# Gate tiles of the second block: one 512-column product with the high weights, evicted by two engines

## The chip, the cores and the metric

The program runs on one core of one Trainium2 chip. The metric is the device time of one execution in microseconds, as the median of several runs. The engines of the core are TensorE (matrix products into PSUM), VectorE, ScalarE, GpSimd and SyncE (which issues the loads of the weights). Each works through its own queue in order, and they wait for one another by counting semaphores.

## The reference

The program is a stack of two blocks of two layers each over 256 tokens of width 1024, in float32. The change touches the second block. One of its layers computes:

```python
h = rmsnorm(x, norm_mix)
proj = h @ w_in
qa, ka, va, qb, kb, vb, qc, kc, vc, gates = jnp.split(proj, points, axis=-1)
o_a = swa_sink_attention(...)         # sliding window, with sinks
o_b = stick_breaking_attention(...)
o_c = moba_attention(...)
g = jax.nn.sigmoid(gates.reshape(B, S, N_BRANCHES, D_MODEL) + b_gate.reshape(N_BRANCHES, D_MODEL))
merged = (g[:, :, 0] * (o_a @ w_branch[0])
          + g[:, :, 1] * (o_b @ w_branch[1])
          + g[:, :, 2] * (o_c @ w_branch[2]))
x = x + merged @ w_out
h = rmsnorm(x, norm_ffn)
u = causal_depthwise_conv(h @ w_up, conv_w, conv_b)
u_a, u_v = jnp.split(u, 2, axis=-1)
x = x + (jax.nn.silu(u_a) * u_v) @ w_down
```

`gates` is 3 x 1024 columns of `h @ w_in`, or 24 tiles of 128.

## The kernel before

Features lie on the 128 partitions and tokens on the free axis, so a product is a tile of 128 output features by 256 tokens, summed over 8 contraction steps of 128 (`KD`). To hold float32 accuracy each product is made of three in a faster format: weights and input are split into a high and a low part, and a step adds high weights times high input, low weights times high input, and high weights times low input. So a unit, which is one output tile, is 8 x 3 matmuls of 256 columns into one half of a PSUM bank.

The weights of every unit take the same way. SyncE loads 128 x 1024 values into one of four slots of `raw`, ScalarE writes their high part to `w_hi` (`split_ahead`, L946), VectorE subtracts it and writes the low part to `w_lo` (`split_ahead`, L1346). Both work three units ahead: in the tick of unit q they split the weights of unit q+3. ScalarE may write a slot only when the unit that read it is done (`acc_done`), and that is the unit just before, q-1.

In the second block the projection is one stretch of 48 units (the phase `fill`) behind 6 units of its own. Tile f of the projection is unit q = f - 6; the units 0 to 23 give queries, keys and values (`U2`), the units 24 to 47 the gate tiles (`gates`). `block2_items` lays the attention out by hand into ticks, one unit in each tick, and `IN_TICK` sets the order inside a tick: the values, weights, turns and scores of the attention first, then outputs and rotations, and the unit last. All engines walk the same list (`pe_attend`, `act_attend`, `dve_attend`), and each does its own part of an item. So in a tick VectorE's weight split stands behind its score and output work, and ScalarE's split and eviction stand behind its exponentials. Among the ticks of the gate units, 25, 29, 33 and 37 begin with scores of the third attention, 27, 31, 35 and 39 have its weights on VectorE, 28, 32, 36 and 40 its transposes, 29, 33, 37 and 41 its values; 24 and 26 have rotations with TensorE and VectorE work, 25 and 28 transposes of V. A sigmoid over 8 gate tiles stands on ScalarE in tick 42, a second in tick 44, and the third behind the last unit (tick 48).

The units use two banks in turn, `bank[q % 2]`. `pe_unit` waits until the low weights are there and until `acc_free` counts unit q-2 as evicted (L2634). After its last matmul it counts `acc_done`. ScalarE then evicts the tile (`act_unit`); for a gate tile it adds the bias on the way into `gates` (L1237), and counts `acc_free` itself. The sigmoid waits until `acc_free` has counted the tiles that it reads (`act_sigmoid`). Behind the attention the `branch` phase multiplies the three outputs and VectorE weighs them with the gates (L1711, L1713).

Elsewhere in the kernel there is a form with two products in a step already: `two_part` (L2283) multiplies the high weights with the high and the low input in one matmul of 512 columns into a whole bank, and the low weights with the high input in one of 256. The units that use it are evicted with two additions or a copy and an addition, for instance in the `residual` branch of `dve_gemm` (L1673 and L1680).

Of the kernel before, what the change touches and what calls it, by code (L numbers as in the profile page):

```python
# [34 lines left out]
F32R = mybir.dt.float32r  # L35
ALU = mybir.AluOpType
ACT = mybir.ActivationFunctionType
AX = mybir.AxisListType
P = 128
D = 1024  # L40
KD = D // P
S = 256
# [9 lines left out]
N_QKV = 30  # L52
N_GATE = 24
SWA_TILES = 6
# [69 lines left out]
def build_program(nc, x, c, ctx, c_ctx, w_mod, b_mod, norm_g, ffn_w_in, ffn_w_out, w_in, conv_w, pool_w,  # L124
# [3 lines left out]
    K = 1024  # L128
    base = 17 * K
    region = {}  # L130
# [7 lines left out]
    def fixed(name, shape, dt, offset):  # L138
        return nc.alloc_sbuf_tensor_at(name, shape, dt, offset=offset)
# [27 lines left out]

    X2 = fixed("X2", [P, KD, S], F32, region["x"] + 24 * K)
    gates = fixed("gates", [P, N_GATE, S], F32, region["x"])
    H2_hi = fixed("H2_hi", [P, KD, S], F32R, region["x"] + 32 * K)  # L170
    H2_lo = fixed("H2_lo", [P, KD, S], F32R, region["x"] + 40 * K)
    U2 = fixed("U2", [P, N_QKV, S], F32, region["g"])
    merged = fixed("merged", [P, KD, S], F32, region["g"] + 30 * K)
    T2 = fixed("T2", [P, KD, S], F32, region["g"] + 30 * K)
# [82 lines left out]
    def vec(name, index, n=1):  # L257
        i = vec_at[name] + index
        return vecs[:, bass.ds(i, n)] if not isinstance(i, int) else vecs[:, i:i + n]
# [8 lines left out]
    bank = [psum[:, b, :] for b in range(8)]  # L268
# [6 lines left out]
    def sem(name):  # L275
        return nc.alloc_semaphore(name)
# [16 lines left out]
    acc_free = sem("acc_free")  # L293
# [89 lines left out]
    rope_pool = sem("rope_pool")  # L383

    gate_done = sem("gate_done")
    k_swap_done = sem("k_swap_done")
    merge_step = sem("merge_step")
    final_mul = sem("final_mul")
# [135 lines left out]
    for layer in range(DEPTH):  # L524
# [17 lines left out]
        else:  # L542
# [3 lines left out]
        fill = gemm("fill", 12, KD, width, tile_source(w_in[layer], tiles), moving="h", dst="U", tiles=tiles,  # L546
                    widths=(512,) * 4 + (width,) * 8)
# [389 lines left out]
    def _(act):  # L937
# [284 lines left out]
        def act_unit(at_, q, part, parts, split=True):  # L1222

            ph = at_["fill"]
            if part == 0 and split:
                split_ahead(ph, q % 4, q // 4)
            if part == parts - 1:
                f = ph.more["tiles"][q]
                width = ph.more["widths"][q]
                src = bank[q % 2][:, 0:width]  # L1230
                act.wait_ge(acc_done, ph.start + q + 1)
                if at_["block"] == 1:
                    act.activation(U[:, f, 0:width], src, ACT.Copy).then_inc(acc_free, 1)
                elif f < N_QKV:
                    act.activation(U2[:, f, :], src, ACT.Copy).then_inc(acc_free, 1)  # L1235
                else:
                    act.activation(gates[:, f - N_QKV, :], src, ACT.Identity,  # L1237
                                   bias=vec("b_gate", at_["layer"] * N_GATE + f - N_QKV)).then_inc(acc_free, 1)

        def act_scores(j):  # L1240

# [96 lines left out]
    def _(dve):  # L1338
        def split_ahead(ph, u, i):

            t = ph.start + u + AHEAD + ph.stride * i
            slot = (ph.start + u + AHEAD) % SLOTS
            if isinstance(t, int) and t >= total:
                return
            dve.wait_ge(hi_done, t + 1)
            dve.tensor_tensor(w_lo[:, slot, :], raw[:, slot, :], w_hi[:, slot, :].bitcast(F32),  # L1346
                              ALU.subtract).then_inc(lo_done, 1)
# [490 lines left out]
        def dve_pooled(mx):  # L1838

            w = mx["streams"] * S  # L1840
            dve.wait_ge(mix_act, mx["act0"] + 2 + 2 * mx["streams"])
            src = U[:, 6:8, 0:w]
            dve.tensor_copy(U_r[:, 16:18, 0:w], src).then_inc(mix_split, 1)
            dve.wait_ge(mix_split, 2 * mx["layer"] + 1)
            dve.tensor_tensor(U_r[:, 18:20, 0:w], src, U_r[:, 16:18, 0:w].bitcast(F32), ALU.subtract).then_inc(mix_split, 1)
# [134 lines left out]
        def dve_sb_out(z):  # L1980
            dve_split_out(z, O_hi[:, 4 + z["pair"], :], O_lo[:, 4 + z["pair"], :])

        def dve_attend(at_):
            for what, arg in at_["items"]:
                if what == "unit":
                    q, part, parts = arg
                    if at_["streams"] == 2 and (q, part) == (1, 0):
                        dve_turn_v(at_, 0)
                    if part == 0:
                        split_ahead(at_["fill"], q % 4, q // 4)  # L1990
                elif what == "scores":
                    dve_scores(at_, arg)
                elif what == "weights":
                    dve_weights(arg)
                elif what == "out":
                    dve_out(arg)
                elif what == "bias":
                    dve_bias(at_, arg)
                elif what == "turn_v":
                    if at_["streams"] == 1 or arg > 0:  # L2000
                        dve_turn_v(at_, arg)
                elif what == "rope":
                    dve_rope(at_, arg)
                elif what == "rope_add":
                    dve_rope_add(at_, arg)
                elif what == "swap":
                    dve_swap(at_)
                elif what == "sb_scores":
                    dve_sb_scores(arg)
                elif what == "sb_log":  # L2010
                    dve_sb_log(arg)
                elif what == "sb_remain":
                    dve_sb_remain(arg)
                elif what == "sb_out":
                    dve_sb_out(arg)
                elif what == "conv_in":
                    dve_conv_in(at_["mixed"])
                elif what == "conv_out":
                    dve_conv_out(at_["mixed"])
                elif what == "pooled":  # L2020
                    dve_pooled(at_["mixed"])

        for kind, ph in plan:
            if kind == "tokens":
# [160 lines left out]
    def _(pe):  # L2185
# [440 lines left out]
        def pe_unit(at_, q, part, parts):  # L2626

            ph = at_["fill"]
            t = ph.start + q
            width = ph.more["widths"][q]  # L2630
            xh, xl = (H_hi, H_lo) if at_["block"] == 1 else (H2_hi, H2_lo)
            if part == 0:
                pe.wait_ge(lo_done, t + 1)
                pe.wait_ge(acc_free, ph.start + max(q - 1, 0))  # L2634
            for k in range(KD // parts * part, KD // parts * (part + 1)):
                if at_["block"] == 2 and q == 0:
                    pe.wait_ge(h_lo_done, at_["h0"] + k + 1)
                wh, wl = (w[:, t % SLOTS, k * P:k * P + P] for w in (w_hi, w_lo))
                o = bank[q % 2][:, 0:width]
                pe.matmul(o, wh, xh[:, k, 0:width], start=k == 0, stop=False)  # L2640
                pe.matmul(o, wl, xh[:, k, 0:width], start=False, stop=False)  # L2641
                ins = pe.matmul(o, wh, xl[:, k, 0:width], start=False, stop=k == KD - 1)  # L2642
            if part == parts - 1:
                ins.then_inc(acc_done, 1)
# [196 lines left out]
```

## Time and profile before

| | |
|---|---|
| median of 3 runs | 2579.12 us (2579.09 to 2583.27) |
| the profiled execution, its own time | 2584.46 us |
| its span, first to last instruction | 2582.7 us |
| TensorE busy | 2544.2 us, 99% of the span |
| VectorE busy | 1890.9 us, 73% |
| ScalarE busy | 1135.8 us, 44% |
| GpSimd busy | 377.2 us, 15% |
| granted TensorE clock, mean | 0.995 |

The profile is one execution recorded by the hardware profiler. Times in it count from the first instruction. A matmul's shown length contains the time in which it passes through the array, so matmuls overlap in the list, and the time that a matmul takes from the others is the distance from its start to the start of the next. On VectorE and ScalarE too the next instruction may begin some 0.1 us before the shown end of the one before. The granted clock is the share of the full TensorE clock: 1.00 is 2.4 GHz, 0.50 is 1.2 GHz.

### The profile page before, as it was taken

What the parts mean: (1) busy time and instruction counts of PE and PEld (TensorE: products, weight loads), DVE (VectorE), ACT (ScalarE), POOL (GpSimd) and SP (SyncE); (2) the same over time, 40 slices, a digit from 0 to 9 for tenths busy, and PEclk for the clock granted to TensorE, in tenths of its full rate; (3) what the DMA queues carried; (4) which work ended last, traced back from release to release, by engine and by line L of the source; (5) the groups of instructions that cost most, each with busy time, mean ns of one, the idle gap of its engine ahead of it and who ended that gap; (6) DMA issues with size and microseconds to landing.
All of it is one profiled execution on the core that took longest, in us unless ns stands there. A gap on an engine that the chain in (4) does not pass through costs nothing. (4 is left out here: it accounts for less than half of the span.)

```text
span 2582.7 us, 42830 instructions
## 1 busy us (share of the span) xinstructions
PE 2544.2 (99%) x15838; PEld 2240.6 (87%) x15838; DVE 1890.9 (73%) x2926; ACT 1135.8 (44%) x1784; POOL 377.2 (15%) x360
## 2 busy tenths in 40 slices
PE   8999999999999999999999999999999999999999
PEld 5888889779888888888887888889999998999998
DVE  5899985666868678687465777776578877657886
ACT  3222233444222233222244555655656565555655
POOL 2101010241101020000021200210021121002111
PEclk8999999999999999999999999999999999999999
DMA  8766653134554535554332466544566654456664
GB/s 259 212 196 194 196 175 98 58 90 133 154 172 147 178 109 170 163 163 155 88 106 84 125 194 188 155 140 126 160 180 180 186 173 139 123 161 182 179 182 129
DMA packets 656085, 400.48 MB, mean 155 GB/s; under 512 B 12079, under 2 KB 620914, under 8 KB 655792
## 3 DMA queue, kind: packets, MB, share of 16 engines
q1 hardware_dynamic: 653632, 394.67, 50.9%
q0 software_dynamic: 2080, 3.50, 0.8%
q8 instruction: 109, 1.79, 0.3%
q14 instruction: 56, 0.46, 0.1%
q10 hardware_dynamic: 208, 0.07, 0.0%
HBM read 397.14 MB, written 1.05 MB: 154 GB/s over the span
## 5 line engine op out<-in xcount | busy, mean ns | idle before, releaser
L1346 DVE TENSOR_TENSOR w_lo<-raw,w_hi 128x1024 fp32r<-128x1024 f32 x605 | 757.3, 1252 | 260.1 <-ACT w_hi L946 256.5
L946 ACT ACTIVATE w_hi<-raw 128x1024 fp32r<-128x1024 f32 x605 | 635.2, 1053 | 403.8 <-PE psum L2511 180.1
L2509 PE MATMUL psum<-H_both,w_hi 128*128 128x512 f32 x1024 | 398.7, 389 | 1.4 <-DVE g L1647 1.4
L2510 PE MATMUL psum<-H_both,w_lo 128*128 128x512 f32 x1024 | 398.4, 389 | 0.0
L2511 PE MATMUL psum<-H_both,w_hi 128*128 128x512 f32 x1024 | 398.4, 389 | 0.0
L2102 POOL TENSOR_TENSOR G_both<-g,G_both 128x512 f32 (+3 forms) x132 | 153.6, 1165 | 1327.9 <-ACT G_both L1090 879.8
L1402 DVE SCALAR_TENSOR_TENSOR quad_acc<-quad_ring,c_pad,quad_acc 128x512 f32<-128x512 f32 x448 | 337.1, 810 | 0.8
L2509 PEld LDWEIGHTS psum<-H_both,w_hi 128*128 128x128 f32 x1024 | 192.2, 188 | 42.0 <-DVE g L1647 1.8
L2640 PE MATMUL psum<-H_hi,w_hi 128*128 128x256 f32 x768 | 228.0, 297 | 0.7 <-ACT U L1235 0.7
L2511 PEld LDWEIGHTS psum<-H_both,w_hi 128*128 128x128 f32 x1024 | 192.2, 188 | 40.0
L2510 PEld LDWEIGHTS psum<-H_both,w_lo 128*128 128x128 f32 x1024 | 192.2, 188 | 39.6
L2641 PE MATMUL psum<-H_hi,w_lo 128*128 128x256 f32 x768 | 217.7, 283 | 0.0
L2642 PE MATMUL psum<-H_lo,w_hi 128*128 128x256 f32 x768 | 217.5, 283 | 0.0
L2509 PE MATMUL psum<-H_hi,w_hi 128*128 128x256 f32 x720 | 204.3, 284 | 1.8 <-DVE w_lo L1346 1.8
L2510 PE MATMUL psum<-H_hi,w_lo 128*128 128x256 f32 x720 | 203.7, 283 | 0.0
L2511 PE MATMUL psum<-H_lo,w_hi 128*128 128x256 f32 x720 | 203.7, 283 | 0.0
L1090 ACT ACTIVATE G_both<-g 128x512 f32 (+1 forms) x66 | 41.8, 633 | 275.8 <-DVE g L1647 275.8
L2640 PEld LDWEIGHTS psum<-H_hi,w_hi 128*128 128x128 f32 x768 | 147.4, 192 | 10.1 <-issue 9.6
L2509 PE MATMUL psum<-G_both,w_hi 128*128 128x512 f32 (+1 forms) x420 | 153.8, 366 | 0.9 <-DVE w_lo L1346 0.9
L2511 PE MATMUL psum<-G_both,w_hi 128*128 128x512 f32 (+1 forms) x420 | 153.2, 365 | 0.0
L2510 PE MATMUL psum<-G_both,w_lo 128*128 128x512 f32 (+1 forms) x420 | 153.2, 365 | 0.0
L2641 PEld LDWEIGHTS psum<-H_hi,w_lo 128*128 128x128 f32 x768 | 147.7, 192 | 3.0 <-issue 2.9
(314 smaller groups left out, 5591.0 us busy)
## 6 DMA issues: line engine op xcount, KB each, us to landing
raw<-ffn_w_in SPq DMA_DIRECT2D x172, 512.0 KB, 4.6
raw<-w_in SPq DMA_DIRECT2D x148, 512.0 KB, 3.9
quad_ring<-w_mod SPq DMA_DIRECT2D x64, 1024.0 KB, 5.2
raw<-w_up SPq DMA_DIRECT2D x88, 512.0 KB, 4.5
raw<-ffn_w_out SPq DMA_DIRECT2D x64, 512.0 KB, 4.7
raw<-w_out SPq DMA_DIRECT2D x32, 512.0 KB, 3.9
raw<-w_down SPq DMA_DIRECT2D x32, 512.0 KB, 4.1
raw<-ffn_w_out SPq DMA_DIRECT2D x32, 384.0 KB, 3.4
```

The lines of the kernel that those rows point to most:

```text
L946: act.activation(w_hi[:, slot, :], raw[:, slot, :], ACT.Copy).then_inc(hi_done, 1)
L1090: act.activation(G_hi[:, 2 * i + v - 2, 0:width], g32[:, v - 2, 0:width], ACT.Copy).then_inc(g_hi_done, 1)
L1346: dve.tensor_tensor(w_lo[:, slot, :], raw[:, slot, :], w_hi[:, slot, :].bitcast(F32), ALU.subtract).then_inc(lo_done, 1)
L1402: ins = dve.scalar_tensor_tensor(quad_acc[:, s, :], w, c_pad[:, k, s:s + 1], quad_acc[:, s, :], ALU.mult, ALU.add)
L2102: pool.tensor_tensor(lo[:, 2 * i + e, 0:width], g32[:, e, 0:width], hi[:, 2 * i + e, 0:width].bitcast(F32), ALU.subtract).then_inc(g_lo_do ...
L2509: pe.matmul(o, wh, xh[:, k, 0:width], start=k == 0, stop=False)
L2510: pe.matmul(o, wl, xh[:, k, 0:width], start=False, stop=False)
L2511: ins = pe.matmul(o, wh, xl[:, k, 0:width], start=False, stop=k == kk - 1)
L2640: pe.matmul(o, wh, xh[:, k, 0:width], start=k == 0, stop=False)
L2641: pe.matmul(o, wl, xh[:, k, 0:width], start=False, stop=False)
L2642: ins = pe.matmul(o, wh, xl[:, k, 0:width], start=False, stop=k == KD - 1)
```

## The change

For the gate tiles of the second block `pe_unit` writes a whole bank: one matmul of 512 columns multiplies the high weights with the high and the low input, which lie side by side in a new tile `H2_both` at the old addresses, and one of 256 columns multiplies the low weights with the high input into the first half. ScalarE evicts the first half with the bias, as before, but counts a new semaphore `gate_part`. VectorE waits for that, adds the second half and counts `acc_free`. VectorE does this for unit q in the tick of unit q+1, right behind the weight split of that tick, and for the last unit at the end of the list. What TensorE and the sigmoids wait for is not changed.

```diff
-    H2_hi = fixed("H2_hi", [P, KD, S], F32R, region["x"] + 32 * K)
-    H2_lo = fixed("H2_lo", [P, KD, S], F32R, region["x"] + 40 * K)
+    H2_both = fixed("H2_both", [P, 2, KD, S], F32R, region["x"] + 32 * K)
+    H2_hi, H2_lo = H2_both[:, 0, :, :], H2_both[:, 1, :, :]
...
                     act.activation(gates[:, f - N_QKV, :], src, ACT.Identity,
-                                   bias=vec("b_gate", at_["layer"] * N_GATE + f - N_QKV)).then_inc(acc_free, 1)
+                                   bias=vec("b_gate", at_["layer"] * N_GATE + f - N_QKV)).then_inc(gate_part, 1)
...
+        def dve_gate(at_, q):
+            i = q - (N_QKV - SWA_TILES)
+            dve.wait_ge(gate_part, at_["layer"] * N_GATE + i + 1)
+            dve.tensor_tensor(gates[:, i, :], bank[q % 2][:, S:2 * S], gates[:, i, :], ALU.add).then_inc(acc_free, 1)
+
         def dve_attend(at_):
             for what, arg in at_["items"]:
                 if what == "unit":
...
                     if part == 0:
                         split_ahead(at_["fill"], q % 4, q // 4)
+                    if at_["block"] == 2 and q > N_QKV - SWA_TILES:
+                        dve_gate(at_, q - 1)
...
+            if at_["block"] == 2:
+                dve_gate(at_, at_["fill"].n - 1)
...
                 wh, wl = (w[:, t % SLOTS, k * P:k * P + P] for w in (w_hi, w_lo))
+                if at_["block"] == 2 and q >= N_QKV - SWA_TILES:
+                    o = bank[q % 2]
+                    if k == 0:
+                        pe.matmul(o[:, :], wh, H2_both[:, :, k, :], start=True, stop=False)
+                        pe.matmul(o[:, 0:S], wl, H2_hi[:, k, :], start=False, stop=False)
+                    else:
+                        pe.matmul(o[:, 0:S], wl, H2_hi[:, k, :], start=False, stop=False)
+                        ins = pe.matmul(o[:, :], wh, H2_both[:, :, k, :], start=False, stop=k == KD - 1)
+                    continue
```

## Rows read from the trace of the kernel before

**Rows 1.** Busy time by stretch: PE, PEld, DVE, ACT, POOL, clock, DMA, GB/s.

```profile
1790.00:1872.00 82.00, 82.00 (x682) 78.06 (x681) 49.57 (x71) 47.34 (x87) 2.60 (x2) 1.00 0.52 152
2243.50:2325.00 81.50, 81.50 (x680) 77.64 (x679) 49.30 (x70) 47.26 (x87) 2.49 (x2) 1.00 0.52 151
```

**Rows 2.** Chain of waits from 1836 to 1872 us, shares by line.

```profile
by line: PE psum L2640 30.4%; PE psum L2641 29.6%; PE psum L2642 29.6%; PE psum L2733 4.5%; PE psum L2692 2.4%; PE psum L2708 1.8%; PE psum L2494 0.7%; PE psum L2495 0.7%; PE psum L2496 0.7%
```

**Rows 3.** Timeline of TensorE, matmuls that open units 26, 38, 43 and 47: start, length.

```profile
1798.43 0.28 PE L2641 MATMUL psum<-H_hi,w_lo 128*128 128x256 f32 x1
...
1840.75 0.28 PE L2640 MATMUL psum<-H_hi,w_hi 128*128 128x256 f32 x1
...
1856.78 0.28 PE L2640 MATMUL psum<-H_hi,w_hi 128*128 128x256 f32 x1
...
1868.30 0.28 PE L2640 MATMUL psum<-H_hi,w_hi 128*128 128x256 f32 x1
```

**Rows 4.** Timeline of TensorE, first matmuls of two units of the two-product form.

```profile
1983.37 0.39 PE L2288 MATMUL psum<-G_both,w_hi 128*128 128x512 f32 x1
...
1988.96 0.39 PE L2288 MATMUL psum<-G_both,w_hi 128*128 128x512 f32 x1
```

**Rows 5.** Groups by line and shape on VectorE: busy us, mean ns, idle before.

```profile
L1673 DVE TENSOR_TENSOR X<-psum,X 128x256 f32<-128x256 f32 x32 | 13.5, 422 | 6.7 <-PE psum L2291 6.7
```

**Rows 6.** Timeline of ScalarE in the gate stage of layer 0.

```profile
1839.95 0.37 ACT L1256 ACTIVATE probs<-psum,neg_max 128x128 f32<-128x128 f32 x1 [3.25 <-DVE neg_max L1911]
...
1860.32 1.91 ACT L1291 ACTIVATE gates<-gates 128x2048 f32<-128x2048 f32 x1
1862.12 1.05 ACT L946 ACTIVATE w_hi<-raw 128x1024 fp32r<-128x1024 f32 x1
...
1868.50 0.47 ACT L1237 ACTIVATE gates<-psum,vecs 128x256 f32<-128x256 f32 x1 [1.46 <-PE psum L2642]
1868.87 1.05 ACT L946 ACTIVATE w_hi<-raw 128x1024 fp32r<-128x1024 f32 x1
```

**Rows 7.** Timeline of VectorE in the same stage and just behind it.

```profile
1798.77 2.17 DVE L1346 TENSOR_TENSOR w_lo<-raw,w_hi 128x1024 fp32r<-128x1024 f32 x1 [1.53 <-ACT w_hi L946]
1800.86 0.68 DVE L1870 TENSOR_TENSOR rope_t<-psum,const 128x512 f32<-128x512 f32 x1
...
1842.65 2.54 DVE L1346 TENSOR_TENSOR w_lo<-raw,w_hi 128x1024 fp32r<-128x1024 f32 x2 [1.94 <-ACT w_hi L946]
...
1858.78 2.54 DVE L1346 TENSOR_TENSOR w_lo<-raw,w_hi 128x1024 fp32r<-128x1024 f32 x2 [5.72 <-ACT w_hi L946]
...
1869.96 1.23 DVE L1346 TENSOR_TENSOR w_lo<-raw,w_hi 128x1024 fp32r<-128x1024 f32 x1 [1.66 <-ACT w_hi L946]
...
1876.52 1.22 DVE L1346 TENSOR_TENSOR w_lo<-raw,w_hi 128x1024 fp32r<-128x1024 f32 x1
1877.65 0.69 DVE L1711 TENSOR_TENSOR merged<-psum,gates 128x512 f32<-128x512 f32 x1
```

**Rows 8.** Timeline of all engines near 1663: VectorE's end and TensorE's start behind it.

```profile
1660.69 2.35 DVE L1346 TENSOR_TENSOR w_lo<-raw,w_hi 128x1024 fp32r<-128x1024 f32 x1
...
1663.10 0.39 PE L2296 MATMUL psum<-XG_hi,w_hi 128*128 128x256 f32 x1 [1.29 <-DVE w_lo L1346]
```

**Rows 9.** Timeline of TensorE, three matmuls behind idle time of 1.8 us and more.

```profile
1473.72 0.77 PE L2288 MATMUL psum<-H_both,w_hi 128*128 128x512 f32 x1 [1.84 <-DVE H_both L1790]
...
1687.89 0.91 PE L2663 MATMUL psum<-U,const 128*128 128x256 f32 x2 [1.86 <-DVE U L1602]
...
2142.50 0.67 PE L2663 MATMUL psum<-U,const 128*128 128x256 f32 x2 [1.86 <-DVE U L1602]
```

**Rows 10.** Busy time by stretch right behind each; columns as in rows 1.

```profile
1688.00:1692.00 4.00, 4.00 (x20) 3.88 (x21) 4.00 (x10) 0.00 (x0) 0.74 (x1) 0.57 0.91 270
1474.00:1476.00 2.00, 2.00 (x8) 1.71 (x8) 2.00 (x6) 1.44 (x3) 0.00 (x0) 0.50 0.00 0
2143.00:2147.00 4.00, 4.00 (x30) 3.51 (x29) 2.85 (x6) 0.93 (x2) 0.77 (x2) 1.00 0.99 288
```

More of the change, by code:

```diff
@@ L385, in build_program @@
     gate_done = sem("gate_done")
+    gate_part = sem("gate_part")
     k_swap_done = sem("k_swap_done")
```

## The prediction

> **What bounds the kernel now.** I read three views in this order: the busy time of the stage that the change touches, the chain of waits inside it, and the timelines of TensorE, ScalarE and VectorE there. From 1790 to 1872 us, where layer 0 of the second block multiplies its 24 gate tiles, TensorE is busy 82.00 of 82.00 us at a granted clock of 1.00, VectorE 49.57 and ScalarE 47.34; the stage of layer 1, from 2243.5, has the same numbers to 1% [rows 1], so what follows is worked out in layer 0 and counted twice. The chain of waits in it runs almost wholly over the three matmuls of `pe_unit` [rows 2]. So matmul time taken out here is worth its full length, and so is every wait put into TensorE. The idle time of VectorE and ScalarE is no reserve by itself: both work their queue in order and spend that time blocked at a wait.
>
> **What the change removes.** A gate tile is 8 contraction steps of three products of 256 columns. With nothing between them such units start 1856.78, ..., 1868.30, four units apart, so 11.52 / 4 = 2.88 us each [rows 3]. The new form, one product of 512 columns and one of 256, already runs in `two_part` over a tile of the same shape as `H2_both`: two units start 1983.37 and 1988.96 apart, 5.59 / 2 = 2.795 us [rows 4]. A unit gets 0.085 us shorter, and 2 layers x 24 tiles x 0.085 = **4.1 us** lie on the chain. Beside it, the Trainium skill ("TensorE: Matmul & The Clock Gate", Wait — 56ns, not 53.3ns?) puts the fixed cost of one matmul at about 2.5 ns. By that, one matmul less in 384 steps would be worth an estimated 1 us; the rows show 4.1.
>
> **What it adds on VectorE, and what that waits for.** Before, the bank of a gate tile is free when ScalarE has evicted it, one instruction right behind the unit. Now ScalarE evicts the first half, and VectorE must add the second half before `acc_free` counts. TensorE's own wait is unchanged: unit q+2 waits for unit q, since there are two banks. The add for unit q stands in VectorE's queue behind everything of tick q+1, the weight split of that tick included, and that split waits for ScalarE's high part, which stands behind ScalarE's eviction of q and its work of tick q+1. The wait on `gate_part` itself blocks nothing, because that eviction is earlier in ScalarE's queue than the high part that VectorE has just waited for.
>
> No row shows this add. The nearest is the add of 256 PSUM columns to SBUF in `dve_gemm`, 422 ns [rows 5]; a 512-column form with the gates takes 0.69 us [rows 7], so 0.42 is taken and 0.69 is the upper end. VectorE's signal reaches TensorE within 0.06 us (VectorE ends at 1660.69 + 2.35 = 1663.04, TensorE starts at 1663.10) [rows 8].
>
> *A tick with no attention work.* Count from the end of unit q, which is the start of the next unit (1868.30). ScalarE evicts 0.20 later and begins the high part 0.37 after that [rows 6]; VectorE begins its low part at 1869.96, 1.66 after the end [rows 7]. The next VectorE instruction follows a low part by 1.13 [rows 7], so the add runs from 2.79 to 3.21, and TensorE may begin unit q+2 at 3.27. Unit q+1 took 2.795, so TensorE stands for 0.47 us, and at every second unit, since the delayed unit gives the next add its time.
>
> *A tick with attention scores (25, 29, 33, 37).* Here VectorE first masks and reduces scores, and ScalarE's exponentials wait for that (the first at 1839.95 had waited 3.25 us) [rows 6]. In tick 37 the low part begins only at 1842.65 [rows 7]. The add for unit 36 then ends at 1842.65 + 1.13 + 0.42 = 1844.20, and unit 38 begins at 1844.26. Without it, it would begin at 1840.75 - 0.085 = 1840.67 [rows 3]. The stall is 3.6 us. Ticks 29 and 33 have the same order, so also 3.6 each. In tick 25 the low part runs from 1798.77 and the next instruction starts at 1800.86 [rows 7]; the add ends at 1801.28, unit 26 begins at 1801.34 instead of about 1798.31 - 0.085 (its second matmul starts at 1798.43, one 0.12 later) [rows 3]: 3.1 us.
>
> *The sigmoids (ticks 42 and 44).* ScalarE's queue has the first sigmoid ahead of the high part, so the low part of tick 42 begins at 1858.78 [rows 7]. The add for unit 41 ends at 1860.33, unit 43 begins at 1860.39 instead of 1853.90 + 2.795 = 1856.70, where 1853.90 is 1856.78 - 2.88 [rows 3]: 3.7 us. In tick 44 the second sigmoid takes 1862.12 - 1860.32 = 1.80 of ScalarE's queue [rows 6], so the 3.27 of a plain tick becomes 5.07 against 2.795: 2.3 us. One plain stall of 0.5 is left before the end (unit 47). The other ticks have no score or sigmoid and follow a stall; there the adds are in time.
>
> Per layer 3.1 + 3 x 3.6 + 3.7 + 2.3 + 0.5 = 20.4 us, both layers **40.8 us**. Nothing gives this back: behind the stage TensorE bounds the branch products too, and weights that arrive earlier help nobody.
>
> **What the stalls do to the clock.** In this trace TensorE stood for 1.86 us before 1687.89 and the granted clock of the next 4 us was 0.57, that is the 1.2 GHz level for most of it; after 1.84 us at 1473.72 it was 0.50; after 1.86 us at 2142.50 it stayed 1.00 [rows 9, 10]. Of three idle times of this length two were followed by the lower level. One costs 4 x (1 - 0.57) = 1.7 us of work [rows 10]. The change makes 12 idle times longer than these (four score ticks and two sigmoids in each layer). With two in three, 8 x 1.7 = **13.6 us**; the bounds are 0 and 12 x 1.7 = 20.4.
>
> **The sum.** 40.8 - 4.1 + 13.6 = +50.3 us. The profiled execution took 2584.46 us (span 2582.7); with the change it would take 2634.8. The median of the runs is 2579.12, lower by 5.34, so I forecast 2579.1 + 50.3 = **2629.4 us**.
>
> **Rivals.**
> 1. The clock holds. Only stalls and saving count: 2579.1 + 36.7 = 2616 us. For it: 1.00 after the idle time at 2142.50. Against it: the two others, and that all new ones are longer.
> 2. The clock falls after each of the 12: 36.7 + 20.4 = +57.1, 2636 us. For it: the new idle times are 1.2 to 2 times as long as those of the rows. The Trainium skill bears on this one ("TensorE: Matmul & The Clock Gate", Why this matters for your kernels): it says that an idle gap between bursts of matmuls puts the clock back to its lower level. By that rule this would be the likeliest; the row at 2142.50 does not agree for 1.86 us.
> 3. Not slower. If the add comes in time, only the 4.1 us are left: 2575 us. The place is VectorE's queue, and the point is 2.795 us after a unit's end; the add must be done 0.06 before that. It would need the weight split of the same tick not to stand ahead of the add, or ScalarE's high part to come at least 0.5 us earlier in plain ticks and 3.6 in score ticks. For it: VectorE is idle 40% of the stage [rows 1]. Against it: the order of its queue in the diff.
> 4. The saving is not there, because a 512-column product with its two halves 8 KB apart runs slower than in `two_part`: the 4.1 us go, 2634 us with the rest as forecast. Against it: the unit of [rows 4] reads its halves in the same way.
>
> **How the numbers follow.** Forecast (8 of 12 falls, give or take three) 0.54, rival 1 0.18, rival 2 0.18, rival 4 0.04, rival 3 0.04, and 0.02 for a mixture near no change. The range reaches from rival 1 less an eighth of its stalls (hops of 0.1 to 0.4 us read a little too long), 2616 - 5 = 2611, to rival 2 with the long add (14 x 0.27 = 3.8) and falls that last half as long again (10.2), 2650; I take 2609 to 2650. About 0.2%, 5 us, is what a measurement of this kernel can tell from no change. Faster by more than that is hardly possible even in rival 3 (4.1 us): 0.01; the same 0.05; slower 0.94.
>
> **What would show it.** In the new profile TensorE's list of waits should name VectorE's add as the releaser of the 512-column matmul of the gate tiles, 14 times, some 41 us in all, the longest 3.7. A score tick should show high part, low part, add and TensorE's restart in this order, within 2.7 us. Units should start 2.795 apart where nothing stops them, the add should take 0.42 us, and slices with a granted clock below 1 should appear around the two gate stages only. The prediction is wrong if the adds run before the low part of their tick, if the stall in score ticks is under 3 us, or if another engine than VectorE releases the gate units.

## The result, and the profile after

With the change the kernel takes 2641.68 us (median of 4 runs, 2639.86 to 2647.58). The runs of the kernel before beside it had a median of 2579.47. The ratio is 1.0236 with an interval of 1.0224 to 1.0248: slower, inside the range, 12 us above the forecast of 2629.4. The profiled execution took 2639.86 us.

The first three lines are the head of the profile of the changed kernel: span, busy time by engine, and the granted clock of TensorE in 40 slices.

```profile
span 2638.1 us, 42110 instructions
...
PE 2560.5 (97%) x15454; PEld 2233.7 (85%) x15454; DVE 1906.3 (72%) x2974; ACT 1136.4 (43%) x1784; POOL 377.7 (14%) x360
...
PEclk9999999999999999999999999999999999889999
```

The span grew by 55.4 us (the profiled execution of the kernel before was one of its slower ones). VectorE has 15 us of work more, which TensorE doesn't notice as such. The two slices with an 8 (the gate stage of layer 1) had a 9 before. TensorE's list of waits names the rest (line waited for, us in all, times, longest):

```profile
PE psum L2652 <- DVE gates L1987: 38.6, 14, 3.6
```

L2652 is the first product of 512 columns of a gate tile, L1987 VectorE's new add. The seven waits of layer 0, from the timeline of TensorE (start, length, then in brackets the idle time before it):

```profile
1797.68 0.47 PE L2652 MATMUL psum<-H_both,w_hi 128*128 128x512 f32 x1 [2.91 <-DVE gates L1987]
...
1815.57 0.47 PE L2652 MATMUL psum<-H_both,w_hi 128*128 128x512 f32 x1 [3.48 <-DVE gates L1987]
...
1834.56 0.77 PE L2652 MATMUL psum<-H_both,w_hi 128*128 128x512 f32 x1 [3.49 <-DVE gates L1987]
...
1854.70 0.77 PE L2652 MATMUL psum<-H_both,w_hi 128*128 128x512 f32 x1 [3.50 <-DVE gates L1987]
...
1875.41 0.76 PE L2652 MATMUL psum<-H_both,w_hi 128*128 128x512 f32 x1 [3.63 <-DVE gates L1987]
...
1885.86 0.47 PE L2652 MATMUL psum<-H_both,w_hi 128*128 128x512 f32 x1 [1.90 <-DVE gates L1987]
...
1892.12 0.47 PE L2652 MATMUL psum<-H_both,w_hi 128*128 128x512 f32 x1 [0.38 <-DVE gates L1987]
```

These are units 26, 30, 34, 38, 43, 45 and 47. What holds unit 34 is seen in the timelines of ScalarE and VectorE in tick 33:

```profile
1830.16 0.37 ACT L1257 ACTIVATE probs<-psum,neg_max 128x128 f32<-128x128 f32 x1 [3.25 <-DVE neg_max L1912]
...
1831.76 1.06 ACT L947 ACTIVATE w_hi<-raw 128x1024 fp32r<-128x1024 f32 x1
...
1832.85 1.22 DVE L1347 TENSOR_TENSOR w_lo<-raw,w_hi 128x1024 fp32r<-128x1024 f32 x1 [1.94 <-ACT w_hi L947]
1834.00 0.42 DVE L1987 TENSOR_TENSOR gates<-psum,gates 128x256 f32<-128x256 f32 x1
```

Read it downwards: exponentials that wait for VectorE's maxima, high part, low part that waits for the high part, add, and 0.14 us behind the add TensorE. The high and low part are those of a weight tile that nobody needs yet. In the kernel before the same order stood there [rows 6, 7], and nobody waited for its end.

The second cost is the clock. Below is busy time by stretch in the changed kernel (columns as in rows 1; the figure behind the busy times of the five engines, ahead of the DMA share, is the granted clock), behind four of these waits:

```profile
1816.00:1820.00 4.00, 4.00 (x17) 3.40 (x16) 1.98 (x7) 0.00 (x0) 0.00 (x0) 0.57 0.84 230
1834.00:1841.00 7.00, 6.44 (x22) 5.56 (x23) 2.97 (x9) 1.07 (x3) 0.00 (x0) 0.54 0.51 150
1875.00:1882.00 7.00, 6.59 (x22) 5.71 (x23) 1.72 (x3) 1.10 (x2) 0.00 (x0) 0.54 0.49 150
1886.00:1890.00 4.00, 4.00 (x24) 3.50 (x25) 1.18 (x2) 1.04 (x2) 0.00 (x0) 1.00 0.79 235
```

Behind 3.48 us of standing the next 4 us run mostly at the 1.2 GHz level, as in rows 10. Behind 3.49 and 3.63 us it is 7 us at 0.54, twice as long; behind 1.90 us the clock stays at 1.00. Read in steps of half a microsecond over both gate stages, nine waits are followed by such a stretch. The clock that is missing in each, summed, is 1.71 us of full-clock work in three of them and 3.41 or 3.42 in six: 25.6 us in all. Not all of it is paid: about 3.1 us lie inside the waits themselves (the clock falls up to 1.05 us before TensorE starts again), and a product doesn't take quite twice as long at the low level (one of 512 columns in a row of them holds TensorE for 0.43 us from its start to the next, against 0.23 at 1.00).

From the last `sb` values (the end of the second attention) to the first branch product the two gate stages took 82.9 us each before and take 110.3 and 114.4 now: 59.0 us more. What this is made of is seen against the kernel with the scaling moved, the last but one of the experiments below: it has the same products in the same order, no wait for the add, and stages of 81.5 us. Matmul by matmul, from each start to the next, the changed kernel takes 41.7 us more in the 14 places with a wait (38.6 of idle time, and some 0.2 each in which the shown end of the matmul ahead runs on), 20.0 us more where the clock is low, and nothing more elsewhere. With the 2.7 us by which that kernel's two stages are shorter than before, 41.7 + 20.0 - 2.7 = 59.0.

### The profile page after: what moved, and what is told of

It is laid out like the page before. It is cut to its first block and busy times, and to the rows that moved or that the text cites. A ratio compares the mean times of both kernels' runs of the same rounds, so it can differ in the third digit from the quotient of the medians.

```text
span 2638.1 us, 42110 instructions
## 1 busy us (share of the span) xinstructions
PE 2560.5 (97%) x15454; PEld 2233.7 (85%) x15454; DVE 1906.3 (72%) x2974; ACT 1136.4 (43%) x1784; POOL 377.7 (14%) x360
## 3 DMA queue, kind: packets, MB, share of 16 engines
HBM read 397.14 MB, written 1.05 MB: 151 GB/s over the span
## 5 line engine op out<-in xcount | busy, mean ns | idle before, releaser
L2519 PE MATMUL psum<-H_both,w_hi 128*128 128x512 f32 (+1 forms) x1744 | 603.0, 346 | 2.5 <-DVE w_lo L1347 1.8
L2520 PE MATMUL psum<-H_both,w_lo 128*128 128x512 f32 (+1 forms) x1744 | 602.1, 345 | 0.0
L2521 PE MATMUL psum<-H_both,w_hi 128*128 128x512 f32 (+1 forms) x1744 | 602.1, 345 | 0.0
L2519 PEld LDWEIGHTS psum<-H_both,w_hi 128*128 128x128 f32 x1744 | 330.3, 189 | 44.2 <-DVE w_lo L1347 2.9
L2521 PEld LDWEIGHTS psum<-H_both,w_hi 128*128 128x128 f32 x1744 | 330.4, 189 | 40.0
L2520 PEld LDWEIGHTS psum<-H_both,w_lo 128*128 128x128 f32 x1744 | 330.4, 189 | 39.7
L2659 PE MATMUL psum<-H_both,w_hi 128*128 128x256 f32 (+1 forms) x576 | 187.0, 325 | 1.5 <-DVE U L1703 0.9
L2661 PE MATMUL psum<-H_both,w_hi 128*128 128x256 f32 (+1 forms) x576 | 176.6, 307 | 0.0
L2660 PE MATMUL psum<-H_both,w_lo 128*128 128x256 f32 (+1 forms) x576 | 176.5, 306 | 0.0
L1685 DVE SCALAR_TENSOR_TENSOR X<-psum,modv,X 128x256 f32<-128x256 f32 x160 | 71.3, 479 | 98.4 <-PE psum L2521 56.2
L2656 PE MATMUL psum<-H_both,w_hi 128*128 128x512 f32 x336 | 134.4, 433 | 0.0
L2659 PEld LDWEIGHTS psum<-H_both,w_hi 128*128 128x128 f32 x576 | 109.5, 190 | 23.3 <-issue 18.0
L1088 ACT ACTIVATE sil<-psum 128x512 f32<-128x512 f32 x66 | 39.5, 598 | 200.0 <-PE psum L2521 193.2
L2301 PE MATMUL psum<-G_both,w_hi 128*128 128x512 f32 x336 | 119.7, 396 | 0.0
```

The costliest lines, as they stand in the source:

```text
L2301: return pe.matmul(bank[b][:, :], wh, both[:, :, k, 0:S], start=False, stop=k == ph.k - 1)
L2656: ins = pe.matmul(o[:, :], wh, H2_both[:, :, k, :], start=False, stop=k == KD - 1)
```

## The experiments

Each kernel starts from the changed one. The runs of the kernel before, on the same chip, had a median of 2580.84 us for the first four, 2580.12 for the next two and 2582.01 for the last two; the ratios stand against those.

### The add at the head of its tick

```diff
                     if part == 0:
                         split_ahead(at_["fill"], q % 4, q // 4)
-                    if at_["block"] == 2 and q > N_QKV - SWA_TILES:
-                        dve_gate(at_, q - 1)
...
+            items, seen_q = at_["items"], -1
+            for n_item, (what, arg) in enumerate(items):
+                if at_["block"] == 2 and (n_item == 0 or items[n_item - 1][0] == "unit"):
+                    seen_q += 1
+                    if N_QKV - SWA_TILES < seen_q < at_["fill"].n:
+                        dve_gate(at_, seen_q - 1)
```

> VectorE's add for unit q now stands at the very beginning of tick q+1, ahead of the attention work and of the weight split; nothing else differs from the changed kernel. Theory (the add is late because of its place in VectorE's queue, and the idle time then lowers the clock): the add ends 1.1 us after its unit, no gate unit waits for VectorE any more (0 us instead of 38.6), no low clock in the two stages, and only the saving of the shorter units is left: 2579.5 - 4.1 = 2575 us, at most 2578. Rival (the add itself, or the wait on gate_part that now blocks VectorE ahead of its attention work, is what costs): scores, weights and splits come later, gate units or the turns wait, and the time stays above 2585 us.

Measured: 2587.55 us (2585.47 to 2591.19), ratio 1.0027 (1.0016 to 1.0039). The place in the queue is the cause of nearly the whole loss: only the order on VectorE differs from the changed kernel, and 55 of 62 us are back. The expectation is missed all the same: not faster than before, 6.7 us slower. Its list of waits (line waited for, us in all, times, longest):

```profile
PE psum L2655 <- DVE gates L1987: 6.3, 10, 0.8
```

One of these waits, in the timeline of all engines of that kernel, behind score tick 37:

```profile
1837.73 1.07 ACT L947 ACTIVATE w_hi<-raw 128x1024 fp32r<-128x1024 f32 x1
...
1838.68 0.48 ACT L1238 ACTIVATE gates<-psum,vecs 128x256 f32<-128x256 f32 x1
...
1838.83 1.22 DVE L1347 TENSOR_TENSOR w_lo<-raw,w_hi 128x1024 fp32r<-128x1024 f32 x1 [1.95 <-ACT w_hi L947]
...
1839.97 0.41 DVE L1987 TENSOR_TENSOR gates<-psum,gates 128x256 f32<-128x256 f32 x1
...
1840.54 0.47 PE L2655 MATMUL psum<-H_both,w_hi 128*128 128x512 f32 x1 [0.72 <-DVE gates L1987]
```

The add for unit 37 is first in tick 38, but tick 38 begins on VectorE only when the low part of tick 37 is through, and that one still waits for ScalarE's exponentials and high part. Putting the add ahead of one split leaves the split of the tick before.

### The add behind the attention work, ahead of the split

```diff
                     if part == 0:
-                        split_ahead(at_["fill"], q % 4, q // 4)
-                    if at_["block"] == 2 and q > N_QKV - SWA_TILES:
-                        dve_gate(at_, q - 1)
+                    if at_["block"] == 2 and q > N_QKV - SWA_TILES:
+                        dve_gate(at_, q - 1)
+                    if part == 0:
+                        split_ahead(at_["fill"], q % 4, q // 4)
```

> The add stands right before the weight split of the tick instead of right behind it, still behind the attention work of the tick. Theory: the stalls of plain ticks and of the sigmoid ticks go, since what delayed the add there was only the split that waits for ScalarE's high part. In the score ticks 29, 33 and 37 the add still follows scores and outputs, ends about 1.15 us later than in plain ticks and holds the unit after next for about 0.5 us: 6 waits, 3 us in all, none long enough to lower the clock. Time 2579.5 - 4.1 + 3.0 = 2578 us. Rival (the wait for ScalarE's eviction, not the split, holds the add): stalls of over 2 us stay in the sigmoid ticks and the time is over 2595 us.

Measured: 2587.79 us (2585.62 to 2591.1), ratio 1.0027 (1.0018 to 1.0036).

```profile
PE psum L2652 <- DVE gates L1987: 5.5, 12, 0.8
```

The long stalls go when the add passes nothing but the one weight split; the split's wait for the high part was the link that the prediction blamed. The attention work by itself is good for less: in score ticks 29, 33 and 37 the add stands behind masking, maxima and an output split and is 0.32 to 0.35 us late. The longest wait, 0.83, is behind the first sigmoid and has the cause of the first experiment: the low part of the tick before, late by that sigmoid. The expectation is missed by 10 us, with 5.5 us of waits in 12 where it had 3.0 in 6, and part of the rest shows in the waits of the weight loads of gate units, the first of which now meets a split that the add has put back:

```profile
PEld psum L2652 <- DVE w_lo L1347: 4.7, 8, 1.1
```

Matmul by matmul, against the same kernel with the scaling moved, the two gate stages are 8.4 us longer in the first experiment and 9.0 us in this one, more than the 6.3 and 5.5 us in the lists: the list counts a wait only from the shown end of the matmul ahead, and leaves out the shortest. Of these two places in VectorE's queue neither is free.

### The stalls kept, TensorE kept busy in them

Products that nobody reads fill TensorE's time ahead of the long waits; bank 2 is free there.

```diff
+                n_fill = {30: 15, 34: 15, 38: 15, 43: 15, 45: 8}.get(q, 0) if at_["block"] == 2 else 0
+                if n_fill:
+                    pe.wait_ge(misc_read, at_["misc_at"]["v", 4] + 1)
+                for _ in range(n_fill):
+                    pe.matmul(bank[2][:, :], w_hi[:, t % SLOTS, 0:P], H2_both[:, :, 0, :], start=True, stop=True)
                 pe.wait_ge(acc_free, ph.start + max(q - 1, 0))
```

> The changed kernel, but in ticks 30, 34, 38, 43 and 45 TensorE multiplies something into an unused bank (15, 15, 15, 15 and 8 products of 512 columns, whose result nobody reads) before it waits for the add, so that it is busy in about 3.4 and 1.8 us of what were idle times. The units start when they did. Theory (idle time lowers the clock, which costs some 24 us beside 39 us of waiting): the low clock is left only behind tick 26, the sum of waits for VectorE falls to about 8 us, and the time falls by about 20 us, to 2618 to 2626. Rival (the remainder over the waits comes from something else in the stage, or the clock falls for another reason than idling): the clock falls as before and the time stays at 2640 us.

Measured: 2621.13 us (2620.26 to 2625.82), ratio 1.0159 (1.0143 to 1.0174), as expected. Its waits, and busy time by stretch over most of both gate stages:

```profile
PE psum L2657 <- DVE gates L1987: 7.2, 6, 2.9
...
1810.00:1885.00 75.00, 74.14 (x416) 60.70 (x415) 39.65 (x68) 37.89 (x67) 0.00 (x0) 1.00 0.41 124
2275.00:2360.00 85.00, 84.16 (x483) 68.99 (x482) 43.95 (x74) 42.74 (x73) 0.00 (x0) 1.00 0.42 123
```

Gate units are as late as in the changed kernel, but TensorE doesn't stand, the clock is 1.00 over both stretches, and the time is 20.6 us shorter. That difference is the clock's part, taken by itself. The two gate stages of the profiled executions are 18.7 us shorter, which fits the 20.0 us of the changed kernel's trace, since one stretch of low clock is left here, behind the unfilled wait of unit 26 in layer 1. It also shows that the stalls, with the clock held but for that stretch, make the kernel 1.6% slower.

### The same with half as many products

```diff
-                n_fill = {30: 15, 34: 15, 38: 15, 43: 15, 45: 8}.get(q, 0) if at_["block"] == 2 else 0
+                n_fill = {30: 7, 34: 7, 38: 7, 43: 7, 45: 0}.get(q, 0) if at_["block"] == 2 else 0
```

> As the run with busy stalls, but only 7 such products in ticks 30, 34, 38 and 43 and none in 45: TensorE is idle for about 1.9 us there instead of 3.5, as long as the three idle times from which the forecast took its price of 1.7 us each. If that price belongs to idle times of this length, the low stretches get half as long as behind the full stalls, about 1.7 us of work each in two of three cases, and the time is about 2630 us (2625 to 2634). If the length of the idle time does not matter, low stretches cost 2.7 us each as in the changed kernel and the time stays at 2640 us. If idle times of 1.9 us mostly do not lower the clock, it comes to about 2620 us.

Measured: 2629.74 us (2625.15 to 2630.71), ratio 1.0182 (1.0167 to 1.0198), as expected. The waits, and busy time by stretch behind three that lasted 1.80, 1.84 and 1.91 us:

```profile
PE psum L2657 <- DVE gates L1987: 25.7, 14, 2.9
...
1837.00:1841.00 4.00, 4.00 (x16) 3.37 (x15) 1.57 (x7) 0.52 (x2) 0.00 (x0) 0.57 0.87 247
1855.00:1859.00 4.00, 3.93 (x22) 3.47 (x23) 2.57 (x8) 0.82 (x2) 0.00 (x0) 1.00 0.62 181
1875.00:1879.00 4.00, 4.00 (x17) 3.43 (x16) 0.92 (x2) 0.00 (x0) 0.00 (x0) 0.57 0.80 240
```

Twelve of the waits are of 1.8 us or more. Six are followed by low clock: both unfilled ones of 2.9 us and four of the ten of 1.8 to 2.2 us, fewer than two in three. In each of the six 1.71 us of full-clock work is missing, in none 3.4. So the size of the prediction's price was right for idle times like those of rows 9, and it was carried to idle times twice as long, where it is not right.

### ScalarE evicts both halves

Here TensorE doesn't wait for the add. ScalarE copies the second half into one of four SBUF tiles and counts the bank free; VectorE waits for that, adds in SBUF, at its place in the changed kernel, and counts `gate_part`, for which the sigmoids now wait.

```diff
+    gate_low = fixed("gate_low", [P, 4, S], F32, region["g"] + 30 * K)
...
-                                   bias=vec("b_gate", at_["layer"] * N_GATE + f - N_QKV)).then_inc(gate_part, 1)
+                                   bias=vec("b_gate", at_["layer"] * N_GATE + f - N_QKV))
+                    i = f - N_QKV
+                    if i >= 4:
+                        act.wait_ge(gate_part, at_["layer"] * N_GATE + i - 3)
+                    act.activation(gate_low[:, i % 4, :], bank[q % 2][:, S:2 * S], ACT.Copy).then_inc(acc_free, 1)
...
-            dve.tensor_tensor(gates[:, i, :], bank[q % 2][:, S:2 * S], gates[:, i, :], ALU.add).then_inc(acc_free, 1)
+            dve.tensor_tensor(gates[:, i, :], gate_low[:, i % 4, :], gates[:, i, :], ALU.add).then_inc(gate_part, 1)
```

> ScalarE evicts both halves of a gate tile's bank, the second into four rotating SBUF tiles, and counts the bank free; VectorE adds the two in SBUF at the same place of its queue as in the changed kernel, with nobody of TensorE waiting for it. Theory (the add behind VectorE's queue made the stalls, ScalarE can carry a second eviction): TensorE waits in the gate stages for less than 1 us in all, no low clock there. What is left is the worth of the form. If a unit is 0.085 us shorter everywhere, as the prediction had it: each stage is 80.6 us instead of the 82.6 to 82.9 of before, and the time 4.1 us below before, about 2576. If the form is worth that only where units follow each other without other work between, as the first two experiments hint (stages 3.0 us longer with 2.9 us of waits): stages 82 to 82.7, and 2578 to 2580. Rival: ScalarE's second evictions (24 x 0.37 us of its queue) delay exponentials and high parts, TensorE waits for ScalarE in ticks 38 and 43 for 0.2 to 1 us each, and the time is 2582 to 2586.

Measured: 2584.76 us (2583.72 to 2586.16), ratio 1.0013 (1.0004 to 1.0022). No gate unit waits for VectorE any more. ScalarE's second eviction makes one unit in each layer late, unit 44 behind the first sigmoid, by 0.3 us (from the start of unit 43 to that of unit 44 it is 3.08 us, with nothing late 2.8). And the kernel is still not faster than before: stages of 84.5 us each. The list of waits has a new first line:

```profile
PE psum L2732 <- DVE probs L1951: 4.1, 8, 0.5
```

One of the eight, in the timelines of VectorE and TensorE of that kernel:

```profile
1812.05 1.23 DVE L1352 TENSOR_TENSOR w_lo<-raw,w_hi 128x1024 fp32r<-128x1024 f32 x1 [1.95 <-ACT w_hi L948]
1813.19 0.42 DVE L1992 TENSOR_TENSOR gates<-gate_low,gates 128x256 f32<-128x256 f32 x1
1813.63 1.23 DVE L1352 TENSOR_TENSOR w_lo<-raw,w_hi 128x1024 fp32r<-128x1024 f32 x1
1814.78 0.42 DVE L1992 TENSOR_TENSOR gates<-gate_low,gates 128x256 f32<-128x256 f32 x1
1815.11 0.17 DVE L1940 RECIPROCAL row_inv<-row_sum 128x4 f32<-128x4 f32 x1
1815.32 1.00 DVE L1951 TENSOR_SCALAR probs<-probs,row_inv 128x128 f32<-128x128 f32 x4
...
1816.38 0.88 PE L2732 MATMUL psum<-const,probs 128*128 128x128 f32 x6 [0.51 <-DVE probs L1951]
```

Two adds stand ahead of the scaling of the softmax weights, and TensorE's transposes wait for that scaling. Three units in a row and the wait behind them take 9.21 us here and took 8.73 before the change. None of the theories on record had this wait.

### The same with three products of 256 columns

```diff
-                        pe.matmul(o[:, 0:S], wl, H2_hi[:, k, :], start=False, stop=False)
-                        ins = pe.matmul(o[:, :], wh, H2_both[:, :, k, :], start=False, stop=k == KD - 1)
+                        pe.matmul(o[:, 0:S], wh, H2_hi[:, k, :], start=False, stop=False)
+                        pe.matmul(o[:, 0:S], wl, H2_hi[:, k, :], start=False, stop=False)
+                        ins = pe.matmul(o[:, S:2 * S], wh, H2_lo[:, k, :], start=False, stop=k == KD - 1)
```

> The same kernel as the one before it, but from the second contraction step on the 512-column product is written as two products of 256 columns into the two halves, so three matmuls a step as before the change; evictions and adds are unchanged. The difference of the two kernels is the price of the form alone: 2 x 24 x 7 products less. Prediction's value (0.085 us for 8 steps): 3.6 us between the two, stages 1.8 us longer than in the other. If the form is worth nothing beside other work: under 1 us.

Measured: 2586.44 us (2584.92 to 2587.48), ratio 1.0020 (1.0011 to 1.0029). The stages are 85.1 us, 0.7 and 0.6 longer than in the kernel above. Neither expectation is met cleanly, and the reason is in view: three units in a row with their wait take 9.21 us in both kernels, for the scaling sets that time whatever the form; the waits for it are only shorter (0.33 instead of 0.5). The worth of the form can't be read while VectorE bounds these stretches.

### The scaling ahead of the split and the add

```diff
+            items = list(at_["items"])
+            if at_["block"] == 2:
+                for n, (what, arg) in enumerate(items):
+                    if what == "weights" and arg["what"] == "moba":
+                        u = max(m for m in range(n) if items[m][0] == "unit")
+                        items.insert(u, items.pop(n))
+            for what, arg in items:
```

> The kernel in which ScalarE evicts both halves, with one more edit: in the four attention jobs of each gate stage VectorE scales the softmax weights before the weight split and the add of the tick that follows the scores, not behind them. Its trace without this edit showed four waits of about 0.5 us per stage of TensorE's transposes for these scaled weights, in place of the waits for the add. Theory (the adds that no longer stop TensorE directly push VectorE's scaling past the end of the third unit): these waits are gone, three units in a row take 2.89 + 2.82 + 2.82 = 8.53 us (8.73 before the change, 9.21 in the kernel without the edit), a stage is 84.3 - 4 x 0.65 = 81.7 us (81.3 to 82.2), and the time 4.6 to 5.6 us below that kernel, 2579 to 2580. Rival (the scaling waits for the exponentials, that is for ScalarE with its second evictions, or the splits that now stand behind it are late for TensorE): stages stay above 83 and the time above 2582.5.

Measured: 2580.86 us (2577.82 to 2583.75), ratio 0.9995 (0.9986 to 1.0005). VectorE and TensorE in that kernel:

```profile
1804.02 0.50 PE L2663 MATMUL psum<-H_both,w_hi 128*128 128x512 f32 x1
...
1806.91 0.39 PE L2663 MATMUL psum<-H_both,w_hi 128*128 128x512 f32 x1
...
1809.73 0.40 PE L2663 MATMUL psum<-H_both,w_hi 128*128 128x512 f32 x1
...
1812.55 0.82 PE L2738 MATMUL psum<-const,probs 128*128 128x128 f32 x6
```

```profile
1808.89 1.23 DVE L1352 TENSOR_TENSOR w_lo<-raw,w_hi 128x1024 fp32r<-128x1024 f32 x1 [1.95 <-ACT w_hi L948]
1810.04 0.42 DVE L1992 TENSOR_TENSOR gates<-gate_low,gates 128x256 f32<-128x256 f32 x1
1810.37 0.17 DVE L1940 RECIPROCAL row_inv<-row_sum 128x4 f32<-128x4 f32 x1
1810.57 1.01 DVE L1951 TENSOR_SCALAR probs<-probs,row_inv 128x128 f32<-128x128 f32 x4
1811.50 1.22 DVE L1352 TENSOR_TENSOR w_lo<-raw,w_hi 128x1024 fp32r<-128x1024 f32 x1
```

The scaled weights are there at 1811.58, a microsecond before the transposes at 1812.55, which wait for nothing. Units follow each other by 2.89, 2.82 and 2.82 us, as expected, and both stages take 81.5 us, 1.3 less than before the change. The new waits are gone and with them the loss. The time is 0.9 us above the expected 2579 to 2580, in a set of runs in which the kernel before was slower too (2582.01 against 2580.12); set against those, the kernel is 5.8 us better than the one without the edit. A gain of 2.7 us in the two stages is too little for the runs to tell from no change.

### That kernel with three products of 256 columns

The edit of the form is the one shown above.

> The kernel before this one with the 512-column product written as two of 256 columns from the second contraction step on; all else alike. With VectorE off the chain the difference is the price of the form alone. The prediction's value, 0.085 us a unit of 8 steps, gives 48 x 0.085 x 7 / 8 = 3.6 us, stages 1.8 us longer (83.5). If the worth of the form is hidden by something else than VectorE's scaling: under 1.5 us between the two.

Measured: 2581.79 us (2578.99 to 2585.41), ratio 0.9999 (0.9990 to 1.0008). Units in a row, from the timeline of TensorE:

```profile
1806.30 0.50 PE L2663 MATMUL psum<-H_both,w_hi 128*128 128x512 f32 x1
...
1809.27 0.40 PE L2663 MATMUL psum<-H_both,w_hi 128*128 128x512 f32 x1
...
1812.14 0.40 PE L2663 MATMUL psum<-H_both,w_hi 128*128 128x512 f32 x1
...
1815.01 0.82 PE L2739 MATMUL psum<-const,probs 128*128 128x128 f32 x6
```

Stages of 82.94 us each, 1.42 longer than in the kernel with the 512-column form in all eight steps, so 2.8 us for both where 3.6 were expected. This is the price of the form with VectorE off the chain: 1.42 x 2 x 8 / 7 = 3.2 us for both layers and all eight steps, where the prediction had 4.1. The medians of the whole kernels, 0.9 us apart, can't settle it; the stages do.

## Why the prediction was right, and where it was off

**The place of the stalls.** Right. TensorE waits 14 times for VectorE's add, 38.6 us in all, against 40.8 forecast. By unit of layer 0 it was 2.91 (3.1 forecast), 3.48, 3.49 and 3.50 (3.6), 3.63 (3.7), 1.90 (2.3) and 0.38 (0.5). The order in a score tick is the one worked out: from the start of the low part to TensorE's restart 1832.85 to 1834.56, 1.71 us; the forecast was 1.13 + 0.42 + 0.06 = 1.61. The hop from the add to TensorE was 0.14, not 0.06. The waits came out a little shorter than forecast since they are idle time and the last matmul of the unit before runs on for some tenths; from start to start, as the forecast counted, they are 41.7 us. Where the add is in the queue was tested by the first two experiments: ahead of the split, stalls of 3.5 us shrink to 0.8 and less.

**The add's own time.** 0.42 taken, 0.417 is its median in the trace. The upper end of 0.69 was not needed.

**The clock: the term that was mis-sized.** Forecast were 8 falls of 12 at 1.7 us each, 13.6. There were 9, which the bounds had; but in six of the nine 3.4 us of full-clock work are missing and not 1.7, and the term is 20.0 us, from start to start. The step that failed is the price: it was read behind idle times of 1.8 and 1.9 us [rows 9, 10] and used for idle times of 3.5. With the idle times cut to that length by the half filling, 1.71 was missing behind each of the four that were followed by low clock. The 6.4 us between 13.6 and 20.0 are half of the 12 by which the forecast was low. The smaller saving (1.4: 2.7 in the stages instead of 4.1) and the longer waits (0.9) bring the forecast's 50.3 to the 59.0 of the two stages; the medians are 62.2 apart, and where the other 3.2 lie the record doesn't show.

**The rivals.** Rival 1 (the clock holds) falls with the nine stretches; what it would have given is what the filled kernel shows, in which the clock holds and the time is 2621. Rival 2 (falls after each of 12) has a time nearer to the result than the forecast's, and its 20.4 us for the clock are almost the 20.0 measured, but not by its mechanism: three of the twelve waits were not followed by a fall (units 26 and 45 of layer 0, unit 45 of layer 1), and the excess is in the length of the others. That its term comes out is luck. Rival 3 (the add comes in time) was the case to be built by hand: it took the second eviction and the scaling moved, and then the two stages were 2.7 us shorter than before, of the 4.1 that it named, and the whole time (0.9995 of the time before, 0.9986 to 1.0005) can't be told from no change. Rival 4 (no saving) falls with the last two kernels, 1.42 us per stage apart.

**The saving.** A unit in a row takes 2.82 us, and 2.87 with three products from the second step on. Of 4.1 us that the forecast took from `two_part`, 3.2 are there by the form alone, and 2.7 in the stages of the best kernel, where unit 44 is late. The fixed cost of one matmul in the Trainium skill ("TensorE: Matmul & The Clock Gate", Wait — 56ns, not 53.3ns?) had led to an estimate of 1 us; the traces show three times that.

**What no step had.** The prediction said that VectorE's idle 40% was no reserve, and applied it to the add alone. It holds for the next consumer too: the scaling of the softmax weights ended 0.2 us before TensorE needed it in the kernel before, so two adds of 0.42 in front of it were enough for a new wait. From the timelines of VectorE and TensorE before, the scaling ends at 1817.31 + 1.01 = 1818.32 and the transposes start at 1818.50:

```profile
1817.31 1.01 DVE L1945 TENSOR_SCALAR probs<-probs,row_inv 128x128 f32<-128x128 f32 x4
...
1818.50 0.82 PE L2708 MATMUL psum<-const,probs 128*128 128x128 f32 x6
```

In the changed kernel this lay hidden behind the larger stalls.

## What to carry to other kernels

When a change puts one more engine between a matmul and the release of its bank, follow that engine's queue to the instruction ahead of the new one and ask what that one waits for; an engine that was busy for 60% of a stage was 3.5 us late here, eight times. Price idle time of TensorE as its length plus the clock behind it, and take the clock's price from idle times as long as the new ones: behind 3.5 us it was twice the size in five of eight waits here, behind 1.8 to 2.2 us in none. When the stall is cured, look for the next consumer in the same queue before counting the gain.

## What the hardware showed that was not expected

How much clock is missing behind a wait, over the waits for the add in the changed kernel and in both filled ones:

| idle time of TensorE, us | waits | followed by low clock | full-clock us missing in each |
|---|---|---|---|
| 0.3 to 0.4 | 8 | 0 | |
| 1.8 to 2.2 | 12 | 4 | 1.71 (all four) |
| 2.9 | 6 | 4 | 1.7 (three), 3.42 (one) |
| 3.5 to 3.6 | 8 | 8 | 1.71 (three), 3.41 or 3.42 (five) |

What is missing comes in two sizes only (from start to start, some 1.4 to 1.5 us were paid for the smaller and 2.4 to 2.9 for the larger in the changed kernel). Idle times of the same 2.91 us went both ways, with nothing, one size or two, so the length of the wait alone doesn't decide; what else does is open.

Filling ten of the waits with products that nobody reads gave back 20.6 of 62 us without any of the stalls being shorter.
